# A query weight piece loaded in two parts, and two broadcast rows replaced by TensorE copies, in a two-block transformer kernel

## The edit

Of the third query piece `pq2` (8 blocks of 128 input rows), blocks 0 to 5 are now loaded right behind `pq1`, into three rooms that nothing uses any more by then: `dft` and `idft`, the transforms' tables, and the last quarter of `arena1`. Blocks 6 and 7 come at the old place, into a quarter of ring slot 2. TensorE takes its weights from there. So rooms 0 and 1 are not free for the first gathers, one further extra room is gone, and three rooms of slot 2 (21 to 23) are free earlier; `ROW_ORDER` is written anew, and ScalarE's two waits on `dotted` follow it. The gain row `g2row` and the last norm's row `flrow` were each read from memory once for every partition (128 x 4 KB each); now one copy of each lands in partition 0, and TensorE spreads them with a product with ones, in four banks that ScalarE copies out.

```diff
@@ -237,8 +237,10 @@
         rowbufs += [ring[:, s_, r * D:(r + 1) * D] for s_ in (3, 5, 2, 1) for r in range(4)]
         rowbufs += [scratch[:, 1, :]]
         assert len(rowbufs) == ROWBUFS
-        rowbufs += [scratch[:, 0, :], arena1[:, 2048:3072], arena1[:, 3072:4096], arena2[:, 2048:3072], arena2[:, 3072:4096]]
-        ROW_ORDER = [*range(10), 32, 33, 30, 31, 10, 11, *range(8), 28, 29, 8, 9, *range(12, 20), 10, 11, *range(8), 28, 29, 8, 9, *range(20, 24), *range(12, 16), *range(24, 28)]
+        rowbufs += [scratch[:, 0, :], arena1[:, 2048:3072], arena2[:, 2048:3072], arena2[:, 3072:4096]]
+        ROW_ORDER = [*range(2, 10), 31, 32, 30, *range(2, 6), 10, 11, *range(21, 24), *range(6, 10), 28, 29, *range(12, 20), *range(2, 6),
+                     10, 11, *range(21, 24), *range(6, 10), 28, 29, *range(12, 16), 20, 0, 1, *range(24, 28)]
+        early_rooms = [room.rearrange("p (k n) -> p k n", k=2) for room in (rowbufs[0], rowbufs[1], arena1[:, 3072:4096])]
         g2row, flrow = arena1[:, 0:1024], arena1[:, 1024:2048]
         finaljunk = actT[:, :, :].rearrange("p c t -> p (c t)").rearrange("p (a d) -> p a d", d=D)
         diag = arena2[:, :].rearrange("p (i c) -> p i c", c=P)
@@ -287,7 +289,7 @@
         def row_count(b, use):
 
             if b >= 30:
-                return 16 * (N_BCAST + 4)
+                return 16 * (N_BCAST + 3)
             return 16 * (use + (N_PRM if b == 28 else 0))
 
         gate_rows = nc.dram_tensor("gate_rows", (1, 2 * D), F32, kind="Internal").ap()
@@ -344,7 +346,7 @@
                    ("o1", A["w_hy_out_2"][0].rearrange("(k p) n -> p k n", p=P), 0),
                    ("wo0", kpiece(A["w_out_2"][0], 0), 1), ("wo1", kpiece(A["w_out_2"][0], 512), 2),
                    ("pq0", kpiece(A["peer_wq_2"][0], 0), 3), ("pq1", kpiece(A["peer_wq_2"][0], 512), 5),
-                   ("pq3", kpiece(A["peer_wq_2"][0], 1536), 1), ("pq2", kpiece(A["peer_wq_2"][0], 1024), 2)]
+                   ("pq3", kpiece(A["peer_wq_2"][0], 1536), 1), ("pq2", kpiece(A["peer_wq_2"][0], 1024)[:, 6:8, :], 2)]
         place2 = {n: (slot, [m for m, _, o in pieces2 if o == slot].index(n) + 1) for n, _, slot in pieces2}
 
         prm_rows, r = [], 0
@@ -992,10 +994,14 @@
 
                 landed(place2, f"pq{j}")
                 w = pview(place2, f"pq{j}")
+                if j in (1, 2):
+
+                    pe.wait_ge(piece2_in[place2["pq1"][0]], 16 * (place2["pq1"][1] + len(early_rooms)))
                 b = bank(f"pq{j}{t}{name}")
                 for i, c in enumerate(chunks):
                     for k in range(KD):
-                        last = mm(psum[:, b, i * P:(i + 1) * P], w[:, k, c * P:(c + 1) * P], actT[:, k, t * P:(t + 1) * P], k, KD)
+                        wk = w[:, k, :] if j != 2 else early_rooms[k // 2][:, k % 2, :] if k < 6 else w[:, k - 6, :]
+                        last = mm(psum[:, b, i * P:(i + 1) * P], wk[:, c * P:(c + 1) * P], actT[:, k, t * P:(t + 1) * P], k, KD)
                 last.then_inc(bank_full[b], 1)
 
             def key_scores(t, g, name="", rows=(0, 1, 2, 3), need=("",)):
@@ -1059,7 +1065,16 @@
                                                 start=j % 4 == 0 and i == 0, stop=j % 4 == 3 and i == ends)
                     last.then_inc(ev("summed"), 1)
 
+            def spread_rows():
+
+                pe.wait_ge(ev("g2_in"), 32)
+                for n in range(4):
+                    b = bank(f"gr{n}", (6, 7))
+                    mm(psum[:, b, :], ones[0:1, 0:P], arena1[0:1, n * 512:(n + 1) * 512], 0, 1).then_inc(bank_full[b], 1)
+
             for j in range(LAST + 1):
+                if j == 2:
+                    spread_rows()
                 sum_rows(j)
 
 
@@ -1168,12 +1183,14 @@
                     sp.wait_ge(ev("grow_sent"), 16 * 4)
                     sp.dma_start(g1row, gate_rows[0:1, 0:D].to_broadcast([P, D])).then_inc(ev("g1_in"), 16)
                 if nm == "pq1":
+                    for i, room in enumerate(early_rooms):
+                        sp.dma_start(room, kpiece(A["peer_wq_2"][0], 1024)[:, 2 * i:2 * i + 2, :]).then_inc(piece2_in[s], 16)
                     sp.wait_ge(ev("hy_ready"), 1)
                     for half, knm in enumerate(("peer_keys1_2", "peer_keys2_2")):
                         sp.dma_start(keyraw[:, half, :, :], A[knm][0].rearrange("h n d -> n h d")).then_inc(ev("tables_in"), 16)
             sp.wait_ge(ev("rowid_ready"), 5)
-            sp.dma_start(g2row, gate_rows[0:1, D:2 * D].to_broadcast([P, D])).then_inc(ev("g2_in"), 16)
-            sp.dma_start(flrow, A["final_norm_g_2"].rearrange("(a n) -> a n", a=1).to_broadcast([P, D])).then_inc(ev("g2_in"), 16)
+            sp.dma_start(g2row[0:1, :], gate_rows[0:1, D:2 * D]).then_inc(ev("g2_in"), 16)
+            sp.dma_start(flrow[0:1, :], A["final_norm_g_2"].rearrange("(a n) -> a n", a=1)).then_inc(ev("g2_in"), 16)
             for t in range(NT):
                 for n in range(2):
                     half = slice(n * 512, (n + 1) * 512)
@@ -1196,7 +1213,7 @@
             pool.dma_start(wroute[:, :, 0:GROUPS], A["w_group"][0].rearrange("(p k) n -> p k n", p=P)).then_inc(ev("bcast_in"), 16)
             pool.dma_start(wroute[:, :, GROUPS:], A["w_expert"][0].rearrange("(p k) n -> p k n", p=P)).then_inc(ev("bcast_in"), 16)
 
-            room_reader = {2: "bo011", 6: "bo111", 10: "bx11", 12: "pq01", 16: "pq11", 20: "pq21", 24: "pq31", 28: "pn11"}
+            room_reader = {0: "pq21", 20: "pq21", 21: "bx11", 2: "bo011", 6: "bo111", 10: "bx11", 12: "pq01", 16: "pq11", 24: "pq31", 28: "pn11"}
             for turn, (table, j) in enumerate(TURNS):
                 tab = A["peer_u_2" if table == "u" else "peer_v_2"][0]
                 for i in range(GROUP):
@@ -1530,7 +1547,7 @@
             queries_out(0, 1)
             queries_out(1, 1)
             gate_exp(0)
-            act.wait_ge(ev("dotted"), 12)
+            act.wait_ge(ev("dotted"), 10)
             queries_out(2, 0)
             queries_out(2, 1)
             scores_out(0, 2)
@@ -1538,7 +1555,7 @@
             queries_out(3, 0)
             queries_out(3, 1)
             scores_out(0, 3)
-            act.wait_ge(ev("dotted"), 14)
+            act.wait_ge(ev("dotted"), 11)
             for g in range(4):
                 scores_out(1, g)
 
@@ -1556,6 +1573,9 @@
             for j in range(LAST + 1):
                 if j:
                     gelu(j)
+                if j == 3:
+                    for n in range(4):
+                        copy_out(f"gr{n}", arena1[:, n * 512:(n + 1) * 512])
                 if j == 6:
                     final_square(0)
                 if 2 <= j + 1 <= LAST:
@@ -2315,7 +2335,8 @@
 
             def into_residual(t):
 
-                dve.wait_ge(ev("g2_in"), 32)
+                for n in range(4):
+                    emptied(dve, f"gr{n}")
                 o, r = scratch[:, 0, :], resid[:, t, :]
                 if t == 1:
                     v(V.tensor_tensor(o, o, g2row, ALU.mult))
```

## The program it belongs to

```python
def peer(h, wq, keys1, keys2, u_tab, v_tab):       # in chunks of 128 tokens
    def chunk(xc):
        q = (xc @ wq).reshape(PEER_CHUNK, PEER_HEADS, 2, half)
        s1 = jnp.einsum('chd,hnd->chn', q[:, :, 0], keys1).astype(jnp.float32)
        s2 = jnp.einsum('chd,hnd->chn', q[:, :, 1], keys2).astype(jnp.float32)
        v1, i1 = lax.top_k(s1, PEER_TOPK)
        v2, i2 = lax.top_k(s2, PEER_TOPK)
        cand = (v1[..., :, None] + v2[..., None, :]).reshape(PEER_CHUNK, PEER_HEADS, PEER_TOPK * PEER_TOPK)
        cidx = (i1[..., :, None] * PEER_N_KEYS + i2[..., None, :]).reshape(PEER_CHUNK, PEER_HEADS, PEER_TOPK * PEER_TOPK)
        best, pos = lax.top_k(cand, PEER_TOPK)
        eidx = jnp.take_along_axis(cidx, pos, axis=-1)
        g = jax.nn.softmax(best, axis=-1)
        ...   # u = u_tab[eidx]; a = gelu(u . xc); the result is the sum of (g * a) * v_tab[eidx]
# after the mixer:
        x = x + g2 * peer(modulate(rmsnorm(x, norm_ffn_g[i]), sh2, sc2), ...)
    return rmsnorm(x, final_norm_g)
```

## Where the time went without the edit

| what | value |
|---|---|
| time, median of 3 | 1713.15 us (1712.43 to 1714.18) |
| the profiled execution's own time | 1715.4 us |
| its span in the profile | 1713.6 us |
| mean granted TensorE clock | 0.916 |
| busy: PE / PEld / DVE / ACT / POOL | 84% / 47% / 56% / 14% / 30% |
| moved by DMA | 565.33 MB, mean 330 GB/s |
| queue q0, which carries the gathers | 268.84 MB |

### One profiled run, no edit

How to read it: one execution, slowest core, us unless ns; L and a number is a source line. 1 busy time by engine, 2 the same in 40 slices (tenths; PEclk the granted TensorE clock), 3 DMA queues, 4 the chain that set the end, 5 groups by cost and what they waited for, 6 DMA issues and landing times.

```text
span 1713.6 us, 16826 instructions
## 1 busy us (share of the span) xinstructions
PE 1434.9 (84%) x6088; PEld 798.1 (47%) x6088; DVE 951.8 (56%) x2069; ACT 244.2 (14%) x435; POOL 515.5 (30%) x541
## 2 busy tenths in 40 slices
PE   7999989999999999999999577917667686766566
PEld 6878454444444343488877475303223232222222
DVE  4979753232322223555454698666948476654744
ACT  3134231010111111301062011000000000010001
POOL 3000000000000000000000556576676757676764
PEclk9999989999999999999999888958878788888888
DMA  9776959999999999844240998799998989999996
GB/s 307 268 266 216 341 242 428 428 428 428 428 429 428 428 428 428 323 148 147 99 136 3 386 344 309 288 407 385 346 409 322 410 326 388 357 394 348 375 380 245
DMA packets 135350, 565.33 MB, mean 330 GB/s; under 512 B 11513, under 2 KB 17446, under 8 KB 122748
## 3 DMA queue, kind: packets, MB, share of 16 engines
q1 hardware_dynamic: 60668, 295.66, 43.3%
q0 software_dynamic: 74416, 268.84, 41.2%
q10 hardware_dynamic: 208, 0.09, 0.0%
HBM read 563.49 MB, written 1.06 MB: 329 GB/s over the span
## 4 chain that ended last, share of the span: by engine, by line
PE 50%; DVE 29%; issue 7%; another core or an unknown queue 6%; POOL 4%; DMA 2%; ACT 1%; POOLq 0%; SPq 0%; DVEq 0%; ACTq 0%
PE psum L426 45%; DVE ring L2274 10%; PE psum L1058 3%; POOL ring L1212 3%; DVE arena L1671 3%; DVE arena L1725 2%; DVE arena L2260 1%; DVE qT L2190 1%; DVE qT L2188 1%; DVE tok L2274 1%; DMA ring<-in_ada_w_dram 1%; DVE kdup L2190 1%; DMA ring<-in_w_in_dram 1%; DVE kdup L2188 1%
## 5 line engine op out<-in xcount | busy, mean ns | idle before, releaser
L1058 PE MATMUL psum<-ring,arena 128*128 128x512 f32 x740 | 368.1, 646 | 188.4 <-DMA ring<-in_peer_v_dram,attnT 110.3
L426 PE MATMUL psum<-ring,arena 128*64 128x512 f32 (+1 forms) x1552 | 340.4, 594 | 1.4 <-DVE arena L1951 1.4
L1058 PEld LDWEIGHTS psum<-ring,arena 128*128 128x128 f32 x740 | 149.9, 205 | 402.0 <-issue 302.1
L1212 POOL DMA_INDIRECT dft<-in_peer_u_dram,attnT x11 | 11.1, 1007 | 928.1 <-DVE attnT L2233 925.1
L426 PE MATMUL psum<-actT,ring 128*128 128x256 f32 (+1 forms) x1424 | 264.1, 346 | 11.8 <-issue 8.3
L426 PEld LDWEIGHTS psum<-actT,ring 128*128 128x128 f32 x1424 | 234.1, 194 | 40.9 <-issue 15.7
L2274 DVE CUSTOM_DVE_ANT_0 ring<-ring,psum 128x1024 f32<-128x1024 f32 x203 | 236.4, 1215 | 17.4 <-issue 9.0
L1212 POOL DMA_INDIRECT ring<-in_peer_u_dram,attnT x203 | 195.4, 962 | 119.5 <-issue 56.4
L1212 POOL DMA_INDIRECT ring<-in_peer_v_dram,attnT x211 | 207.6, 984 | 74.5 <-issue 57.6
L426 PEld LDWEIGHTS psum<-ring,arena 128*64 128x64 f32 (+1 forms) x1552 | 109.1, 137 | 217.2 <-issue 203.8
L1993 DVE TENSOR_TENSOR arena<-arena,psum 128x512 f32<-128x512 f32 x16 | 16.9, 1058 | 203.9 <-PE psum L426 203.9
(11 more groups left out here) (423 smaller groups left out, 1454.5 us busy)
## 6 DMA issues: line engine op xcount, KB each, us to landing
ring<-in_w_gate_dram SPq DMA_DIRECT2D x32, 2048.0 KB, 11.8
ring<-in_w_up_dram SPq DMA_DIRECT2D x32, 2048.0 KB, 15.7
ring<-in_w_down_dram SPq DMA_DIRECT2D x32, 2048.0 KB, 14.7
ring<-in_w_in_dram SPq DMA_DIRECT2D x15, 2048.0 KB, 13.7
ring<-in_ada_w_dram SPq DMA_DIRECT2D x12, 2048.0 KB, 14.9
ring<-in_w_out_dram SPq DMA_DIRECT2D x4, 2048.0 KB, 7.9
ring<-in_peer_wq_dram SPq DMA_DIRECT2D x4, 2048.0 KB, 11.5
ring<-in_w_attn_out_dram SPq DMA_DIRECT2D x2, 2048.0 KB, 7.7
```

The costliest lines, as they stand in the source:

```text
L426: return nc.tensor.matmul(o, lhsT, rhs, start=(k == 0), stop=(k == n - 1))
L1058: last = nc.tensor.matmul(psum[:, 4 + 2 * t + n, :], diag[:, i, :], rowbufs[b][:, n * 512:(n + 1) * 512], start=j % 4 == 0 and i == 0, sto ...
L1212: pool.indirect_dma_start(out=rowbufs[b], out_offset=None, in_=tab, in_offset=bass.IndirectOffsetOnAxis(ap=rowid[:, j // 4, k:k + 1], axis ...
```

## Measured

Slower: a run takes 0.83% more time than it did.

The changed kernel takes 1727.18 us (median of 10 runs, 1724.39 to 1732.53); the kernel before, run beside it, 1714.17 us. The ratio on record is 1.0083, with a 95% interval of 1.0066 to 1.0100 (the two medians alone give 1.0076): 0.8% slower, where 1708 us was forecast. The profiled execution has a span of 1727.2 us, 13.6 us over that of before, at a mean granted clock of 0.908.

The account below looks back on a forecast made before the run. The DMA engines were taken to set the pace from about 940 us to the end. Savings of 3.9 and 2.8 us, at most 6.7, less 1.5 charged, gave 1713.15 - 5.2 = 1708 us, between 1701 and 1714.

Parts of the forecast that it names:

- the wait of 8.55 us for the fourth query piece's rooms: GpSimd's gather wait before 1041.64 us: claimed to stay at 8.55 us, moved along with TensorE.
- whatever else the change costs: Expert-row stage: 1.5 us charged for rooms wanted sooner in the order and removed traffic that only widens holes.
- The prediction's way to a slower kernel: Rows wait for rooms freed later; holes near 990 and 1035 grow 5 us each, ending near 1717; slower 0.11.
- The stall at 960 us: TensorE's 14.56 us standstill from 960.24, taken as instructions queued behind two 2 MB pieces; to shrink by about 3.9 us.
- The broadcasts: Two 0.52 MB broadcasts become single 4 KB rows: 1.05 MB at 372 GB/s, 2.8 us off the saturated part.
- the two terms: Savings in the expert-row stage: 3.9 us from the early query load, 2.8 us from the broadcasts; at most 6.7 us.

## Review

### Why the prediction was wrong

**The main cause.** The change made the kernel 13 us slower because, with the new order of rooms, GpSimd issued 23 gathers without a break, and TensorE was held up for most of that time. In this part of the kernel (995 to 1035 us) TensorE's semaphore increments and its next instructions are held up once GpSimd has issued gathers without a break for 5 to 9 us, one per 1.25 us, and come through 2 to 4 us after GpSimd's next break begins. Before the change a wait for a room of 1.39 us stood at the 37th gather, and the next one, 3.27 us, at the 51st; the slow stretch began at 1010.2 us, just after the third query piece's products, and lasted 12.7 us. With the new order GpSimd ran through from 996.5 us. The slow stretch began at 1003.7, in the middle of those products, and the first gather that had to wait for them was the 54th, so nothing broke the stream until 1024.8; TensorE crawled until 1029.0. GpSimd then waited 12.08 us for the third piece and 11.77 us for the fourth, 23.85 us where it had waited 3.27 and 8.55, together 11.82. That is the 12.0 us by which the lag grew from the 37th gather to the 59th.

It is shown by taking the breaks as the only variable. The changed kernel is slower than the kernel before by a ratio of 1.0083. With one break of about 2 us added before the 36th gather it took 1720.93 us, ratio 1.0036, so the one removed break is about half of the loss; the stream was still 18 gathers long behind it, against 14 before the change. With five, one every five gathers from the 36th to the 56th, it took 1709.49 us, ratio 0.9965 (0.9952 to 0.9978). With the early load and its room order alone, the two rows broadcast as before, the kernel took 1725.17 us, ratio 1.0066, so the loss comes with them.

**The step that failed: the wait of 8.55 us for the fourth query piece's rooms "stays, moved with TensorE", and whatever else the change costs is 1.5 us.** The prediction took TensorE's times as given and moved them along. It put the slow stretch, which was in the timeline before the change as well, at nothing. In its place the runs showed that the start and the end of that stretch depend on when GpSimd pauses, and the waits came to 12.08 and 11.77 us. Up to the 37th gather the charge fits in size: the lag was 1.0 us there, with waits of 6.71 and 3.27 us for the rooms of the first and second piece. The prediction's way to a slower kernel named rooms that are freed later as the reason and priced two holes at 5 us each; it took them as a direct cost of the order, and not as TensorE held up for longer. That is also why the range, with its upper end at 1714, was too narrow.

**The stall at 960 us was to shrink by 3.9 us with 1.57 MB less to load there.** This failed too. The stall of 14.56 us was taken for instructions queued behind two 2 MB loads. With one and a quarter of them it was 16.08 us, and the gather behind it, the 25th, started at 979.61 instead of 978.83. The bytes that were gone did not bring the next gathers forward: these waited for rooms that TensorE frees, and the DMA engines went idle instead, with a share of 0.66 in 980 to 1000 us where it had been 0.90. What makes the stall is open. It has the same sign as the slow stretch: the product that started at 959.97 before the change has its increment recorded at 974.24. In both kernels it ended 4 to 5 us after GpSimd had finished issuing the 24th gather, where it stops for a room. But two other runs don't fit the rule above. In the run with five breaks GpSimd also waited 1.28 us before its gather at 959.4, and the stall still lasted from 959.2 to 974.1. With only the two late rows loaded once, and both 2 MB loads as before, TensorE stood still for 5.96 us only and went on at 968.69, while GpSimd issued without a break until 972.9.

**Instruction loading as the cause.** The Trainium skill (Runtime: NRT & Kernel Launch, section "Instruction fetch mechanics") says that instructions come in 16 KiB blocks by a DMA queue of their own and that the cost is mostly hidden. The trace agrees as to the blocks: 31 packets of 16,384 bytes in queue q8 of the changed kernel. One of them falls into the slow stretch, at 1015.32 us; it took 0.94 us, where the others between 900 and 1090 us took 0.88 to 1.27, and the stretch went on for 14 us behind it. A run in which 17 gathers moved half the bytes, at some 210 instead of 410 GB/s, still had a slow stretch of 25 us. And a late block would not hold back the increment of a product that has run (started at 1003.12, increment recorded at 1029.15). So the runs speak against it; no run tests it by itself.

**The broadcasts: 1.05 MB less was to be worth 2.8 us in the saturated part.** With only this part of the change the kernel took 1714.04 us against 1712.96, ratio 1.0011 (1.0000 to 1.0022). The term is nil or a small loss. Why is open: the traces have the DMA share at 0.96 there, and a share that is all but full did not make the bytes worth their time.

**The forecast as a sum.** With the five breaks put in, the same change gives 1709.49 us where 1708 was forecast. That it comes near is chance: neither of the two terms was found as such, and the breaks also remove the slow stretch that the kernel before had (12.7 us of it at 1010 to 1023).

**What stays open.** Which part of GpSimd's issue holds TensorE up is not shown: the run with half the bytes kept the number of rows and of GpSimd's instructions (the trace has 64 packets for such a gather instead of 128). Unbroken issue is also not enough by itself. From 940 to 958 us, before the change, GpSimd issued 15 gathers without a break and TensorE ran at full pace (32 products of 512 columns in 13.95 us, then 31 of 128 columns in 3.62 us). VectorE made only four row products in those 18 us, while it streamed through the slow stretches behind 997 us. Whether both streams are needed there was not tested; the stall at 960 us went on while VectorE stood idle (968 to 972 us).

### What to carry to other kernels

Where an engine's timeline shows one instruction every microsecond or two with no wait named, and another engine sees that engine's results 10 to 30 us late, look at whether GpSimd issues gathers back to back at the time, and when it pauses; a wait that looks like a loss there may be what lets the other engines through. Before removing the last small wait of such a stream, check which results are due inside it. Here five short breaks over 21 gathers cost less than they gave back: the DMA share was 0.91 in 1000 to 1020 us and 0.97 in 1020 to 1040 with them, against 0.99 and 0.58 without. And bytes taken from a full stretch gain nothing when the next transfer waits for a room and not for the DMA engines.

### What the runs showed of the hardware

- In the changed kernel, while GpSimd issued indirect loads without a break (996.5 to 1024.8 us), TensorE went on at one product per 2 us from 1003.7 on, and the increment of a product that had started at 1003.12 us was recorded at 1029.15. VectorE's row products kept their pace, one per 1.14 us, and no gather waited for them; its small instructions that wait for one another started 0.9 and 1.4 us apart at 1023 to 1026 us instead of 0.2.
- Increments can be late though the products before them ran at full pace: with one break added, a product started at 1009.22, and its increment was recorded at 1029.42, with the slow stretch beginning only at 1011.7 us.
- A break of about 2 us in the stream was enough to put the stretch off: with one it began at 1011.7 instead of 1003.7 us. In the kernel before, with a break of 1.39 us at 1003.0, it began at 1010.2. The one of the five breaks that came to 0.86 us only was followed by a slow stretch at once.
- The stretch does not need full traffic to go on: it lasted 25 us with gathers of 4 KB rows at 410 GB/s, and 25 us where the traffic fell to 210 after its first 8 us. The Trainium skill (SBUF — State Buffer, section "SBUF: two separate sides") has it that DMAs and compute operations cannot slow each other, except through descriptors that GpSimd cannot write. The trace agrees as to the bytes. The disturbed engine here is TensorE, which that exception does not name, and what is late are its increments and instructions; so the sentence must not be read as saying that GpSimd's issue leaves TensorE alone.
- The granted clock fell from 1.00 to 0.50, from 2.4 to 1.2 GHz, within the slow stretch, as TensorE did little, and came back near 1034 us; between 1029.8 and 1034.1 four products took 0.85 us instead of 0.45.
